# The 64-token tile's output projection as two 64-column array tiles, and two steps placed earlier, in a streaming mixer and MoE layer

### What is the reference?

```python
mix = jnp.concatenate([pool, attn], axis=-1) @ w_out        # output projection, 1024 x 1024
x = x + gt_m * rmsnorm(mix, norm_gains[1])
h = (rmsnorm(x, norm_gains[2]) * (1 + sc_f) + sh_f).reshape(B * T, D)
# routed_moe: scores, top 4 of 8 groups, top 6 of 64 experts, then one SwiGLU per chosen expert
scores = jax.nn.sigmoid((h @ w_router).astype(jnp.float32))
ffn = routed_moe(h, w_router, router_bias, w_gate, w_up, w_down) + swiglu(h, ws_gate, ws_up, ws_down)
x = x + gt_f * rmsnorm(ffn.reshape(B, T, D), norm_gains[3])
```

### What does the change do?

Tile 8's projection computes both halves of the output columns in one pass over the eight blocks of the contraction: half 0 into partitions 0 to 63 and half 1 into partitions 64 to 127 of one PSUM bank. ScalarE then copies the second half to the next bank's partitions 0 to 63. `round_x(0)` and `sh_x(0)` stand two tiles earlier in the first loop. In the second loop the transpose and logits of tile 8 stand one step earlier, and VectorE does `route_a` of tiles 7 and 8 one behind the other in step 1.

```diff
--- before.py
+++ after.py
@@ -340,6 +340,7 @@
         pv_mm = sem("pv_mm")
         o_s = sem("o_s")
         mix_mm = sem("mix_mm")
+        wide_s = sem("wide_s")
         ssm_s = sem("ssm_s")
         msm_s = sem("msm_s")
         sqm_s = sem("sqm_s")
@@ -970,17 +971,22 @@
                 if t >= 2:
                     sigmoid(t - 2)
                     act.activation(r2[0:1, 0:1], ss2[0:1, 0:1], ACT.Sqrt)
+                if t == NT - 3:
+                    round_x(0)
+                act.wait_ge(mix_mm, t + 1)
                 if t == NT - 1:
-                    round_x(0)
-                    act.wait_ge(res_s, t)
-                    act.wait_ge(h2a_s, t)
-                    round_x(1)
-                act.wait_ge(mix_mm, t + 1)
+                    b = 2 * (t % 2)
+                    act.activation(bank(b + 1)[r, :], bank(b)[DEC:2 * DEC, :], ACT.Copy).then_inc(wide_s, 1)
+                    act.wait_ge(wide_s, 1)
                 if t >= 1:
                     act.wait_ge(h2_s, t)
                 act.activation(junkf[r, :], pair(2 * (t % 2))[r, :], ACT.Square, accum_out=ss1[r, t:t + 1]).then_inc(ssm_s, 1)
                 if t >= 1:
                     h2t_copy(t - 1)
+                if t == NT - 1:
+                    act.wait_ge(res_s, t)
+                    act.wait_ge(h2a_s, t)
+                    round_x(1)
                 if 1 <= t < 4:
 
                     act.wait_ge(wsh_s, 48)
@@ -1026,10 +1032,10 @@
                 sh_silu(t)
                 if t == NT - 1:
                     xt_copy(0)
+                if t == 1:
+                    h2t_copy(NT - 1)
                 sh_tail(t - 1)
                 if t == 1:
-                    h2t_copy(NT - 1)
-                if t == 2:
                     sigmoid(NT - 1)
                 if t < NT - 1:
                     sh_at_copy(t)
@@ -1330,7 +1336,7 @@
                 r, c = slice(0, ROWS[t]), t // (SEQ // P)
                 if t >= 2:
                     route_a(t - 2)
-                if t == NT - 1:
+                if t == NT - 3:
                     sh_x(0)
                 dve.wait_ge(ssm_s, t + 1)
                 mean_eps(ss1[r, t:t + 1]).then_inc(msm_s, 1)
@@ -1678,6 +1683,15 @@
             def mix(t, between):
                 if t >= 2:
                     pe.wait_ge(res_s, t - 1)
+                if t == NT - 1:
+                    for k in range(KD):
+                        if k == KD // 2:
+                            between()
+                        for half in range(2):
+                            ins = pe.matmul(bank(2 * (t % 2))[DEC * half:DEC * (half + 1), :], hT[:, k, P * t:P * t + DEC],
+                                            wo[:, k, 512 * half:512 * half + 512], start=(k == 0), stop=(k == KD - 1))
+                    ins.then_inc(mix_mm, 1)
+                    return
                 for half in range(2):
                     if half == 1:
                         between()
@@ -1781,8 +1795,8 @@
             for t in range(1, NT):
                 sh_t(t - 1)
                 sh_in(t)
-                if t == 2:
-                    logits(NT - 1)
+                if t == 1:
+                    h2_t(NT - 1)
                 if t == 3:
                     rank(NT - 2)
                     rank(NT - 1)
@@ -1800,7 +1814,7 @@
                 if t < NT - 1:
                     sh_out(t - 1)
                 if t == 1:
-                    h2_t(NT - 1)
+                    logits(NT - 1)
 
 
             def expert(i):
```

### Where does the old version spend its time?

How to read it: one execution, slowest core, us unless ns; L and a number is a source line. 1 busy time by engine, 2 the same in 40 slices (tenths; PEclk the granted TensorE clock), 3 DMA queues, 4 the chain that set the end, 5 groups by cost and what they waited for, 6 DMA issues and landing times.

```text
span 1445.5 us, 25999 instructions
## 1 busy us (share of the span) xinstructions
PE 1323.6 (92%) x5756; PEld 910.8 (63%) x5757; DVE 897.0 (62%) x1401; ACT 741.2 (51%) x1063; POOL 530.3 (37%) x359
## 2 busy tenths in 40 slices
PE   7999997899998999999899999998999999999950
PEld 2457654545455777677676667776777777777730
DVE  3566666916887646667566675576666456676616
ACT  4200006725335446666566665676666456676623
POOL 1100000013666422445445454544445454455430
PEclk9999999999999999999999999999999999999975
DMA  9944404042221636999999999999999888899966
GB/s 342 303 157 160 154 8 121 1 161 88 88 81 45 233 116 231 331 294 326 325 293 321 308 323 307 310 295 312 302 327 313 228 219 262 277 322 315 296 160 220
DMA packets 121321, 335.17 MB, mean 232 GB/s; under 512 B 26289, under 2 KB 28437, under 8 KB 121028
## 3 DMA queue, kind: packets, MB, share of 16 engines
q1 hardware_dynamic: 82344, 279.40, 54.1%
q0 software_dynamic: 38656, 55.16, 17.5%
q10 hardware_dynamic: 284, 0.16, 0.1%
HBM read 306.64 MB, written 62.32 MB: 255 GB/s over the span
## 4 chain that ended last, share of the span: by engine, by line
PE 46%; DMA 27%; DVE 11%; SPq 6%; issue 4%; ACT 3%; POOL 1%; DVEq 1%; ACTq 0%; POOLq 0%
DMA raw<-in_w_up_dram 23%; PE ps L1732 8%; PE ps L1733 8%; PE ps L1734 8%; PE ps L1591 5%; PE ps L1832 5%; DMA arena<-in_w_ada_dram 3%; SPq L596 3%; PE ps L1685 3%; PE ps L1812 3%; DVE arena L1208 1%; SPq L664 1%; SPq L558 1%; PE ps L1596 1%; PE ps L1566 1%
## 5 line engine op out<-in xcount | busy, mean ns | idle before, releaser
L798 POOL DMA_INDIRECT y_acc<-arena,idxs x166 | 318.3, 1918 | 357.7 <-DMA y_acc<-arena,idxs 210.8
L498 DVE TENSOR_TENSOR lo_ring<-raw,hi_gate_up (+1 forms) x128 | 287.6, 2289 | 152.7 <-ACT hi_gate_up L1001 152.7
L1001 ACT ACTIVATE hi_gate_up<-raw (+1 forms) x128 | 238.1, 1909 | 109.0 <-SPq L678 80.8
L1732 PE MATMUL ps<-hi_gate_up,xTh 128*128 x664 | 266.2, 401 | 7.9 <-DVE xTl L1432 5.1
L1734 PE MATMUL ps<-hi_gate_up,xTl 128*128 x664 | 259.2, 390 | 0.0
L1733 PE MATMUL ps<-lo_ring,xTh 128*128 x664 | 259.0, 390 | 0.0
L1832 PE MATMUL ps<-raw,aT 128*128 x332 | 159.0, 602 | 10.0 <-ACT aTh L1061 9.8
L1732 PEld LDWEIGHTS ps<-hi_gate_up,xTh 128*128 128x128 f32 x664 | 124.8, 188 | 37.5 <-issue 14.1
L1734 PEld LDWEIGHTS ps<-hi_gate_up,xTl 128*128 128x128 f32 x664 | 124.6, 188 | 25.0
L1733 PEld LDWEIGHTS ps<-lo_ring,xTh 128*128 128x128 f32 x664 | 124.8, 188 | 24.3
L1591 PE MATMUL ps<-arena 128*128 128x384 f32 (+1 forms) x432 | 134.2, 472 | 1.1 <-DVE arena L1172 1.1
(11 more groups left out here) (254 smaller groups left out, 1924.5 us busy)
## 6 DMA issues: line engine op xcount, KB each, us to landing
raw<-in_w_gate_dram SPq DMA_DIRECT2D x128, 512.0 KB, 5.8
raw<-in_w_up_dram SPq DMA_DIRECT2D x128, 512.0 KB, 8.6
raw<-in_w_down_dram SPq DMA_DIRECT2D x64, 1024.0 KB, 11.7
arena<-in_w_ada_dram SPq DMA_DIRECT2D x32, 512.0 KB, 6.8
arena<-in_x_prompt_dram SPq DMA_DIRECT2D x16, 512.0 KB, 7.2
arena<-in_w_ada_dram SPq DMA_DIRECT2D x3, 2048.0 KB, 16.7
x_rows<-arena SPq DMA_DIRECT2D x8, 512.0 KB, 2.9
h_rows<-arena SPq DMA_DIRECT2D x8, 512.0 KB, 2.6
```

Source lines behind the costliest of these rows:

```text
L498: return eng.tensor_tensor(lo_of(e, m), raw_of(e, m), hi_of(e, m).bitcast(F32), ALU.subtract)
L798: pool.indirect_dma_start(out=y_acc[h], out_offset=bass.IndirectOffsetOnAxis(ap=idxs[b][:, 0:1], axis=0), in_=yw[b][:, HALF[h]], in_offset ...
L1001: act.activation(hi_of(e, m), raw_of(e, m), ACT.Copy).then_inc(round_gu, 1)
L1732: pe.matmul(out, at_h[:, k, :], w_h, start=first, stop=False)
```

### How fast was the old version?

| | before |
|---|---|
| median of 3 runs | 1443.4 us (1443.07 to 1446.53) |
| profiled execution, span | 1445.5 us |
| TensorE matmul busy | 1323.6 us (92%) |
| VectorE busy | 897.0 us (62%) |
| ScalarE busy | 741.2 us (51%) |
| GpSimd busy | 530.3 us (37%) |

### What was predicted before the run?

VectorE was taken to set the pace around the projection loop's end, TensorE close behind. Earlier start -3.5, second routing +6.7 and vanished mask wait -2.2 gave about +1 us: 1444.4 us, between 1440.0 and 1448.0 us.

### Did it help?

New time over old: 1.0037, so close to no change.

| | before | after |
|---|---|---|
| median | 1444.12 us (13 runs, 1438.7 to 1448.2) | 1449.73 us (13 runs, 1444.2 to 1453.29) |
| profiled execution, span | 1445.5 us | 1446.8 us |
| TensorE matmul busy | 1323.6 us | 1322.5 us |
| VectorE busy | 897.0 us | 897.3 us |
| ScalarE busy | 741.2 us | 742.6 us |

The kernel became slower: the ratio is 1.0037, with a 95% interval from 1.0025 to 1.0049, which is 5.3 us (3.6 to 7.1) of 1444.1. The prediction had 1444.4 us and at most 1448.0.

What follows compares the result with a forecast made beforehand.

Steps and rivals of the forecast that it cites:

- the doubled routing: VectorE, ahead of shared tile 2's product: the two last routings one behind the other make that product 6.7 us later.
- the 2.2 us wait for the mask: TensorE's wait for the sample tile's routing mask, ahead of the rank products: said to vanish, -2.2 us.
- the side-by-side array tiles: Sample tile's projection on TensorE: may save up to 7.08 us if they run together; none of it counted.
- the gain from the rounding placed earlier: Start of the second shared tile: about 3.5 us gained, as the shared expert starts right after the projection.
- the wait of 4.65: TensorE's idle 4.65 us after the sample tile's projection, for the rest of tile 0's rounding: claimed to be freed.
- 1.14 for the rounding on VectorE: The rest of tile 0's rounding, put two tiles earlier: adds its 1.14 us to VectorE's chain there.
- tile 6's routing: VectorE at the projection loop's end: a whole routing from 441.09 to about 449.5 us, 8.45 us, ahead of the rounding's rest.
- -3.5 + 6.7 - 2.2: Whole change: earlier shared expert, later product for shared tile 2, vanished mask wait; about +1 us, later stages only shift.
- The forecast of no change: Whole kernel: 1444.4 us predicted, with chance 0.68 that the time stays within 0.3%.

### Why was the prediction wrong?

**The main cause of the outcome.** The change puts VectorE's routing of the sample tile, 6.69 us, behind that of tile 7 and ahead of the product of shared tile 2, which TensorE needs for its next transpose. TensorE waits 8.02 us there. With only that routing put back one step, behind the product, the wait was 1.44 us and the kernel took 0.9973 of the time before (0.9958 to 0.9989), in place of 1.0037 with the whole change. That one step of VectorE is worth some 9 us by the two ratios, and 8.67 us in the profiled executions: the transpose of shared tile 3 starts 90.87 us after tile 4's routing in the changed kernel and 82.20 us with the sample's routing put back. With the routing move alone in the old kernel (no array tiles, no earlier rounding), the wait was 8.04 us and the ratio 1.0042 (1.0026 to 1.0058).

**What was right.** The prediction put the doubled routing there, with 6.7 us, and 6.69 us was measured. It said that the 2.2 us wait for the mask would vanish, and it did. It counted nothing for the side-by-side array tiles, since VectorE sets the end of the loop. The first part of the projection fell from 7.08 us to 3.65 us at full clock; the second stands behind a new wait of 2.93 us for VectorE and took 6.02 us at a granted clock of 0.60. With the tiles alone the ratio was 1.0005 (0.9993 to 1.0018), as the wait for the rounding's rest grew from 4.65 to 6.01 us. On the tiles, the Trainium skill's page "TensorEngine Tiling (Array Packing)", section "Key Properties", says that different tiles can load weights and multiply in parallel; the 3.65 us of this trace agree. The prediction put the gain from the rounding placed earlier at 3.5 us when the second shared tile starts, and 3.53 us was measured at the transpose of shared tile 0, just ahead of it, counted from tile 4's routing, which no version changes. (All places below are counted from that step, called the common step.)

**What was partly luck.** The prediction had its 3.5 us as the wait of 4.65 less 1.14 for the rounding on VectorE. The 3.53 came about otherwise. The shared expert began 5.01 us earlier, and its first products took 5.56 us in place of 7.13, because in the kernel before they ran at a granted clock of 0.51 (451.5 to 455 us) behind the wait; then 3.05 us were lost again, nearly all in a wait of 2.76 us for a rank's input. The prediction also took tile 6's routing to end near 449.5 us; its last step ended at 450.18 us, which does not enter its sum.

**The step that failed.** The sum was -3.5 + 6.7 - 2.2, about +1 us. It took the 3.5 us off in full at the last routings, as if the second routing were laid behind a first one that starts 3.5 us earlier. But the routing of tile 7 started 63.60 us after the common step, and 63.64 us before the change: nothing of the 3.5 us was left there. The term that was mis-sized is the gain, with 0.04 us in place of 3.5. In the changed kernel's trace it went, between the transpose of shared tile 0 and that routing, as follows:

- 1.7 us: behind a wait of 2.76 us for a rank's input TensorE's products ran partly at the half clock. From the first product of shared tile 1 to TensorE's next step behind that group of 24 passed 7.25 us (456.77 to 464.02) in place of 5.56 us (460.69 to 466.25).
- 1.1 us: the logits of the sample tile, 1.08 us from 467.60 to 468.68, now stand ahead of the transpose of shared tile 1.
- 0.6 us: on ScalarE the sigmoid and the load of its table, 1.28 + 0.22 us, now stand ahead of the copy that lets VectorE go on. That copy began 1.49 us after the start of the transpose, 0.86 us before the change.

With the remaining 0.1 us this makes the 3.5. The last two belong to the routing move, and so does a part of the first. With the sample's routing alone put back, the wait for the rank's input was 2.58 us and the products behind it ran at full clock, but the same stretch took 6.19 us, not 5.56: the sample tile's transpose, which the change puts behind these products, was not ready and waited 0.47 us for GpSimd. So about 1.1 of the 1.7 us are the clock's, and they do not come in every execution (with the routing move undone the wait was 2.67 us and the clock was full, too). The runs agree: at the routing of tile 7 the gain is 3.53 us with the routing move undone (60.11 us), 1.08 us with the sample's routing alone put back (62.56) and 0.04 us in the changed kernel. The sample tile's transpose, logits and sigmoid, moved one step earlier, thus took 2.45 of the 3.5 us, which the prediction counted as nothing.

**The sum with what was measured.** The product of shared tile 2 came 6.80 us later, counted from the common step: 6.69 for the second routing, and the rest is small. TensorE's transpose of that tile came 5.94 us later, because before the change TensorE was itself ready for it only 0.9 us after the product's end. By the transpose of shared tile 3 5.30 us were left. There 2.16 us came back as the vanished wait for the mask, and 1.5 us were lost again: 0.46 in a wait for the next rounding's rest right behind the long one, and some 0.9 because the lower clock lasted longer. The granted clock fell in both kernels behind the wait: before, seven of the products behind the 2.16 us wait started 0.43 us behind the one ahead in place of 0.23, and in the changed kernel eleven behind the 8.02 us wait. The 5.30 us are unchanged at the first routed expert (133.48 us against 128.18), and they agree with the 5.3 us (3.6 to 7.1) of the timed difference.

The windows of the changed kernel show the clock. The columns are the stretch, its length, busy time and count of TensorE, its weight loads, VectorE, ScalarE and GpSimd, then the granted clock, the DMA share and GB/s:

```profile
456.00:463.00 7.00, 6.73 (x29) 5.46 (x30) 4.59 (x9) 6.79 (x10) 5.61 (x5) 0.76 0.19 39
...
486.00:493.00 7.00, 6.54 (x19) 5.15 (x19) 0.85 (x2) 1.60 (x3) 0.00 (x0) 0.58 0.30 115
```

0.58 is near the lower of the two levels, 1.2 of 2.4 GHz, for most of the stretch behind the long wait. The kernel with the sample's routing alone put back, in the first of these stretches:

```profile
456.00:463.00 7.00, 6.37 (x35) 5.03 (x36) 4.48 (x9) 6.90 (x10) 5.57 (x5) 1.00 0.20 41
```

**The forecast of no change.** The gain of 3.5 us was real, and the change gave it away together with 5.3 us more. Without the routing move, array tiles and earlier rounding took 0.9976 of the time (0.9961 to 0.9991). As the tiles alone gave 1.0005, the gain is put down to the rounding. The rounding by itself was not run, so it is not shown that it would gain as much without the tiles.

### What carries over to other kernels?

When a step is moved forward on one engine, list what now stands behind it in that engine's program and who waits for that; a routing for which nothing waited one step later cost some 9 us ahead of a product that TensorE waits for. A gain at one point of a pipeline may be taken off a later term only after following it through every wait, and every step the change itself puts in between, up to that term. Where single executions scatter by as much as the effect, count from a step that no version changes to the step after the change, and check that difference against the timed one.

### What did the runs show of the hardware?

After waits of nearly the same length TensorE kept its clock in some executions and lost it in another: behind 2.76 us of waiting the granted clock from 456 to 463 us was 0.76, behind 2.58 us at the same place in another kernel it was 1.00 in that stretch. The stretch of the routed experts, which is the same program in all versions, took between 839.9 us (532.2 to 1372.1 us in the kernel with the sample's routing put back) and 847.0 us (before) in the profiled executions; the granted clock of this stretch was 1.00 in all of them, so it is not the clock; what makes it scatter stays open. Two column tiles of TensorE worked side by side: 16 records of 512 columns took 3.65 us in place of 7.08, at a granted clock of 1.00 in both.
